# Encoder block on eight cores: one state product for both directions, another order where the projections begin, and weights let in between spilled reads

**Profile.** The page is one execution under the profiler, slowest core; times in us unless marked ns, Lnnn a source line. Parts: engine busy times, 40 slices in busy tenths (PEclk is TensorE's granted clock), DMA queues, the critical chain, the costliest instruction groups (busy, mean ns, idle before and its releaser), DMA issues.

```text
span 963.2 us, 10814 instructions; the slowest of 8 cores (952.9 to 963.2 us)
## 1 busy us (share of the span) xinstructions
PE 928.9 (96%) x4113; PEld 752.4 (78%) x4113; DVE 655.0 (68%) x741; ACT 446.1 (46%) x532; POOL 335.7 (35%) x242
## 2 busy tenths in 40 slices
PE   4799999999999999999999999998999999999997
PEld 3488888888888888887877888887778878858886
DVE  4988866657566666667866667667675537449976
ACT  6553343333333333336446655446533334449674
POOL 3222544444425434366768778870000000000000
PEclk9999999999999999999999999999999999999999
DMA  7025324323423233439762554304513255999992
GB/s 243 23 53 177 101 86 143 99 88 100 128 80 120 75 133 99 153 103 310 264 197 67 195 188 135 104 13 163 220 66 131 61 177 186 326 290 314 334 331 78
DMA packets 73379, 148.17 MB, mean 154 GB/s; under 512 B 5232, under 2 KB 37104, under 8 KB 68464
## 3 DMA queue, kind: packets, MB, share of 16 engines
q1 hardware_dynamic: 61008, 135.07, 43.0%
q10 hardware_dynamic: 12320, 12.42, 4.3%
HBM read 126.76 MB, written 20.71 MB: 153 GB/s over the span
## 4 chain that ended last, share of the span: by engine, by line
PE 82%; DMA 6%; DVE 5%; POOL 3%; ACT 2%; issue 2%; SPq 0%; ACTq 0%; DVEq 0%
PE ps L820 53%; PE ps L978 23%; PE ps L987 2%; POOL lo L2523 2%; DMA b_lo<-wout 2%; DMA x<-xT 1%; PE ps L1053 1%; DVE x L1881 1%; DVE a_lo L1863 1%; PE ps L1004 1%; DMA b_spill<-diff 1%; DMA t_lo<-b_spill 1%; ACT hi L1443 1%; DMA wt_raw<-w 1%; PE ps L1061 1%
## 5 line engine op out<-in xcount | busy, mean ns | idle before, releaser
L2001 DVE SCALAR_TENSOR_TENSOR x<-ps,x 128x512 f32<-128x512 f32 x140 | 94.5, 688 | 56.8 <-PE ps L820 55.6
L978 PE MATMUL ps<-wt_part,a_hi 128*128 128x512 f32 (+1 forms) x392 | 119.7, 386 | 2.0 <-ACT x_tok L1659 1.3
L2462 POOL TENSOR_TENSOR gb<-gb,rstd 128x512 f32<-128x512 f32 x21 | 45.8, 2182 | 161.1 <-DVE gb L1921 138.8
L978 PEld LDWEIGHTS ps<-wt_part,a_hi 128*128 128x128 f32 x392 | 72.2, 190 | 17.0 <-DVE wt_part L1844 1.4
L1844 DVE TENSOR_TENSOR wt_part<-wt_raw,wt_part 128x2048 fp32r<-128x2048 f32 (+1 forms) x33 | 73.8, 2254 | 15.2 <-ACT wt_part L1349 15.1
L978 PE MATMUL ps<-wt_part,a_lo 128*128 128x512 f32 (+1 forms) x200 | 76.1, 380 | 0.0
L820 PE MATMUL ps<-t_hi,hi 128*128 128x512 f32 x176 | 69.7, 396 | 3.5 <-DVE x L2001 3.1
L1349 ACT ACTIVATE wt_part<-wt_raw 128x2048 fp32r<-128x2048 f32 (+1 forms) x33 | 61.4, 1891 | 16.9 <-DMA wt_raw<-w 13.0
L820 PE MATMUL ps<-t_lo,hi 128*128 128x512 f32 x176 | 69.1, 393 | 0.0
L820 PE MATMUL ps<-t_hi,lo 128*128 128x512 f32 x176 | 69.0, 392 | 0.0
L820 PE MATMUL ps<-t_hi,hi_a 128*128 128x512 f32 x168 | 66.5, 396 | 1.4 <-ACT diff L1406 1.4
(11 more groups left out here) (369 smaller groups left out, 2261.4 us busy)
## 6 DMA issues: line engine op xcount, KB each, us to landing
wt_raw<-w SPq DMA_DIRECT2D x38, 1024.0 KB, 9.3
st_a<-win SPq DMA_DIRECT2D x21, 512.0 KB, 3.6
st_b<-win SPq DMA_DIRECT2D x21, 512.0 KB, 5.0
b_spill<-diff SPq DMA_DIRECT2D x41, 256.0 KB, 4.9
t_lo<-b_spill SPq DMA_DIRECT2D x20, 512.0 KB, 9.1
low_plain<-w SPq DMA_DIRECT2D x10, 1024.0 KB, 7.1
high_plain<-w SPq DMA_DIRECT2D x9, 1024.0 KB, 15.9
b_spill<-rawv SPq DMA_DIRECT2D x33, 256.0 KB, 5.0
```

What stands on the lines that cost most here:

```text
L978: mm = pe.matmul(to if units[b] < SOLID_UNITS else two(to), left[a], columns(units[b], start, n)[rows], start=first and part == 0, stop=la ...
L2001: dve.scalar_tensor_tensor(out=x[:, m, part], in0=ps[:, bank, :], scalar=0.5, in1=x[:, m, part], op0=ALU.mult, op1=ALU.add).then_inc(xacc, 1)
L2462: pool.tensor_tensor(gb[:, R], gb[:, R], rstd[:, R], ALU.mult).then_inc(g2_scaled, 1)
```

**Starting point.**

- median of 3 runs: 967.98 us (966.47 to 1016.64)
- the profiled execution: 965.03 us
- its span, slowest core (core 7): 963.2 us (other cores 952.9 to 959.4)
- busy: PE, PEld, DVE, ACT, POOL: 96%, 78%, 68%, 46%, 35% of the span
- granted TensorE clock, mean of the core: 0.990 (cores 0.989 to 0.995)
- HBM read, written: 126.76 MB, 20.71 MB
- chain that ended last: PE 82%, DMA 6%, DVE 5%, POOL 3%

**Reference program.**

```python
x = x + 0.5 * swiglu(rmsnorm(x, norm_ffn1), ffn1_w_in, ffn1_w_out)      # 2752 hidden features
h = rmsnorm(x, norm_mix)
q_r, k_r, v_r, g_r, q_a, k_a, v_a, gate_r, gate_a = split(h @ w_in)
# retention, 4 heads of 128, chunks of 128 tokens; one scan per direction, sum of both
#   state over the chunks before (or after) the own one: sum of decay * k^T v
y_ret = group_norm(retention(q_r, k_r, v_r)) * silu(g_r) @ w_ret_out
# attention, 8 query heads and 2 key heads of 64, window of 128 tokens to each side, a sink per head
y_att = window_attention(q_a, k_a, v_a, sink) @ w_att_out
x = x + (sigmoid(gate_r) * y_ret + sigmoid(gate_a) * y_att) @ w_out
x = x + 0.5 * swiglu(rmsnorm(x, norm_ffn2), ffn2_w_in, ffn2_w_out)
return rmsnorm(x, norm_final)
```

**Patch.**

- The state product. Before, the values of a far chunk were weighted twice, for the forward and the backward state, and one matmul per head and chunk moved 256 columns into an accumulator in PSUM. For each far chunk only one of the two directions has a weight other than zero. Now the values are weighted once by the sum of the two weights, the matmul moves 128 columns, and VectorE adds the product, times the side of the chunk (0 or 1), to a forward and a backward state in SBUF. The copy of the states by ScalarE goes away.
- Scores, probabilities and the value product are grouped by pairs of query heads from both key heads instead of by key head; matmuls on rows or columns 0 to 63 and 64 to 127 of TensorE's array alternate.
- In the out stage, for each chunk from the third, the sync engine waits after two of the seven spilled reads until the weights two steps ahead have landed.
- Where the projections begin: the low half of tile 0 stands after the fifth read of the last step and not after the second; the query product q_a comes ahead of the turned x and the column sums; the last two additions of squares come behind the low halves of tiles 1 and 2; tiles 4 and 5 are loaded earlier; the first keys no longer wait for the copy of x; banks are given out otherwise.

```diff
--- before
+++ after
@@ -84,7 +84,7 @@
-GROUPS = ["kv_a", "x_own", "q_a", "sums", "k0", "v0", "k1", "turn_ka", "turn_qa", "turn_k", "v1", "scores0",
+GROUPS = ["kv_a", "q_a", "x_own", "sums", "k0", "v0", "k1", "turn_ka", "turn_qa", "turn_k", "v1", "scores0",
           "k2", "state1", "v2", "turn_p0", "gate0", "k3", "state2", "v3", "scores1", "gate1",
@@ -713,6 +716,8 @@
                     for r in range(NPROD):
+                        if r == 2:
+                            sp.wait_ge(w2_loaded[0], weights_in(4 * (c - 1) + 2))
                         sp.wait_ge(khi, nth_split(c - 1, r))
@@ -749,12 +754,11 @@
             load_tile(3)
+            load_tile(4)
+            load_tile(5)
             sp.dma_start(dist[:, :, :], far).then_inc(dist_loaded, 16)
             sp.dma_start(side[:, :, :], near[:, 0:2 * CH].rearrange("p (c d) -> p c d", c=CH)).then_inc(dist_loaded, 16)
 
-            sp.wait_ge(acc_done, ADDS)
-            load_tile(4)
-            load_tile(5)
             load_tile(6)
@@ -1017,16 +1021,16 @@
+            begin("q_a")
+            pe.wait_ge(xacc, NPROD * NS)
+            project(2, "q_a").then_inc(group_done, 1)
             begin("x_own")
-            pe.wait_ge(xacc, NPROD * NS)
+            pe.wait_ge(acc_done, ADDS)
             for half in range(2):
-                mm = turn(6 + half, lambda j: x[:, 4 * half + j, 0:P], 4)
+                mm = turn(half, lambda j: x[:, 4 * half + j, 0:P], 4)
             mm.then_inc(group_done, 1)
-            begin("q_a")
-            project(1, "q_a").then_inc(group_done, 1)
             begin("sums")
-            pe.wait_ge(acc_done, ADDS)
-            column_sums(0, 0, of_rstd).then_inc(group_done, 1)
+            column_sums(7, 0, of_rstd).then_inc(group_done, 1)
@@ -1048,39 +1052,40 @@
                 pe.wait_ge(v_far_done, c)
+                need(pe, state_added, 2 * (c - 1))
                 for h in range(RH):
-                    at_col = 2 * P * (h % 2)
-                    mm = pe.matmul(ps[:, h // 2, at_col:at_col + 2 * P], k_tok[:, P * h:P * h + P], flat(v_far[:, h, :, :]),
-                                   start=c == 1 and h % 2 == 0, stop=c == CH - 1, skip_group_check=True)
+                    mm = pe.matmul(ps[:, 0, P * h:P * h + P], k_tok[:, P * h:P * h + P], v_far[:, h, :], start=True, stop=True)
                 mm.then_inc(group_done, 1)
 
-            def scores(kv):
-                begin(f"scores{kv}")
-                rows = slice(64 * kv, 64 * kv + 64)
-                for a in range(GRP):
-                    mm = pe.matmul(ps[:, 2 + a, 0:3 * P], qa_t[rows, a, :], ka_t[rows, :], start=True, stop=True)
+            def scores(g):
+                begin(f"scores{g}")
+                for a in range(2):
+                    for kv in range(2):
+                        rows = slice(64 * kv, 64 * kv + 64)
+                        mm = pe.matmul(ps[:, 2 + 2 * kv + a, 0:3 * P], qa_t[rows, 2 * g + a, :], ka_t[rows, :], start=True,
+                                       stop=True)
                 mm.then_inc(group_done, 1)
 
-            def turn_probs(kv):
-                begin(f"turn_p{kv}")
-                pe.wait_ge(p_done, kv + 1)
+            def turn_probs(g):
+                begin(f"turn_p{g}")
+                pe.wait_ge(p_done, g + 1)
                 for j in range(3):
                     mm = turn(2 + j, lambda a: probs[:, a, P * j:P * j + P], GRP)
                 mm.then_inc(group_done, 1)
 
 
 
+            keys(0)
             pe.wait_ge(x_tok_done, 1)
-            keys(0)
             values_of(0)
             pe.wait_ge(rope_term, roped("k0"))
             keys(1)
             begin("turn_ka")
             pe.wait_ge(rotated, turned("ka2"))
-            turn(2, lambda j: ka_tok[:, P * j:P * j + P], 3).then_inc(group_done, 1)
+            pe.wait_ge(va_done, 1)
+            turn(5, lambda j: ka_tok[:, P * j:P * j + P], 3).then_inc(group_done, 1)
             begin("turn_qa")
             pe.wait_ge(rotated, turned("qa"))
-            pe.wait_ge(va_done, 1)
             turn(3, lambda j: qa_tok[:, P * j:P * j + P], QA).then_inc(group_done, 1)
@@ -1128,10 +1133,12 @@
             pe.wait_ge(p_copied, 6)
-            for kv in range(2):
-                mine = slice(64 * kv, 64 * kv + 64)
+            for g in range(2):
                 for j in range(3):
-                    mm = pe.matmul(ps[mine, 5, :], va[:, j, mine], probs_t[kv][:, j, :], start=j == 0, stop=j == 2)
+                    for kv in range(2):
+                        mine, pair = slice(64 * kv, 64 * kv + 64), slice(2 * P * kv, 2 * P * kv + 2 * P)
+                        mm = pe.matmul(ps[mine, 5, 2 * P * g:2 * P * g + 2 * P], va[:, j, mine], probs_t[g][:, j, pair],
+                                       start=j == 0, stop=j == 2)
             mm.then_inc(group_done, 1)
@@ -1166,14 +1173,14 @@
             begin("y")
-            pe.wait_ge(copied, copy_of("states"))
+            pe.wait_ge(state_added, 2 * (CH - 1))
             pe.wait_ge(ret_p_done, 1)
             pe.wait_ge(q_decayed, 2)
             for h in range(RH):
                 cols_h = slice(P * h, P * h + P)
                 pe.matmul(ps[:, 2, cols_h], ret_p[:, h, :], v_own[:, cols_h], start=True, stop=False)
-                pe.matmul(ps[:, 2, cols_h], q_f[:, cols_h], states[:, h, 0, :], start=False, stop=False)
-                mm = pe.matmul(ps[:, 2, cols_h], q_b[:, cols_h], states[:, h, 1, :], start=False, stop=True)
+                pe.matmul(ps[:, 2, cols_h], q_f[:, cols_h], state_f[:, cols_h], start=False, stop=False)
+                mm = pe.matmul(ps[:, 2, cols_h], q_b[:, cols_h], state_b[:, cols_h], start=False, stop=True)
             mm.then_inc(group_done, 1)
@@ -1510,7 +1517,8 @@
                 act.wait_ge(acc_done, 2 + u)
-                act.activation(sq2[2 + u][:, h, :], x[:, m, (L, R)[h]], ACT.Square).then_inc(sq_half, 1)
+                to = ps[:, 6 + h, :] if u == 1 else sq2[2][:, h, :]
+                act.activation(to, x[:, m, (L, R)[h]], ACT.Square).then_inc(sq_half, 1)
@@ -1652,19 +1660,19 @@
                 tile_high(t)
-            act.wait_ge(group_done, ended("sums"))
-            root(ps[:, 0, 0:CH])
-
-            act.wait_ge(group_done, ended("x_own"))
-            act.activation(x_tok[:, :], slot(6), ACT.Copy).then_inc(x_tok_done, 1)
+            act.wait_ge(acc_done, ADDS - 1)
             tile_high(4)
             tile_high(5)
+            act.wait_ge(group_done, ended("sums"))
+            root(ps[:, 7, 0:CH])
+
+            act.activation(x_tok[:, :], slot(0), ACT.Copy).then_inc(x_tok_done, 1)
+            tile_high(6)
             act.activation(lg[:, :], decay_in, ACT.Exp).then_inc(decay_exp, 1)
             act.wait_ge(rinv_done, BY_TOKEN)
             for j, c in enumerate(WIN):
                 v = act.activation(va[:, j, :], ps[:, 3 + j, P:2 * P], ACT.Copy, scale=rinv[:, c:c + 1])
             v.then_inc(va_done, 1)
-            tile_high(6)
@@ -1699,9 +1706,12 @@
                 to = (sig_r, sig_a)[i // 2][:, 4 * (i % 2):4 * (i % 2) + 4, :]
+                if i % 2 == 1:
+                    act.wait_ge(state_added, 2 * (2 if i == 1 else CH - 1))
                 act.activation(to, heads(ps[:, bank_of(f"gate{i}"), :]), ACT.Sigmoid, scale=rinv_own).then_inc(sig_done, 1)
 
             exps(0)
+            tile_high(8)
             copy_probs(0)
@@ -1737,8 +1747,6 @@
             act.activation(g_tok[:, :], ps[:, bank_of("g"), :], ACT.Silu, scale=rinv_own).then_inc(g_silu, 1)
-            act.wait_ge(group_done, ended(f"state{CH - 1}"))
-            act.activation(states[:, :, :, :].rearrange("p h d n -> p (h d n)"), slot(0), ACT.Copy).then_inc(copied, 1)
             root_ahead()
@@ -2029,7 +2037,8 @@
                 dve.wait_ge(acc_done, n)
-                dve.tensor_tensor(two(rstd[:, :]), two(rstd[:, :]), sq2[2 + u], ALU.add).then_inc(acc_done, 1)
+                squared = ps[:, 6:8, :] if u == 1 else sq2[2]
+                dve.tensor_tensor(two(rstd[:, :]), squared, two(rstd[:, :]), ALU.add).then_inc(acc_done, 1)
@@ -2074,7 +2083,7 @@
                             a_low_half(1, XK[(n - 4) // 2], KT + (n - 4) // 2, n % 2)
-                        if s == NS - 1 and n == 4:
+                        if s == NS - 1 and n == 5:
                             tile_low(0)
@@ -2083,8 +2092,6 @@
                     a_low(1, XK[j], KT + j)
-                for u in range(2):
-                    add_tile(u)
             def ffn():
@@ -2185,16 +2192,31 @@
                 dve.wait_ge(group_done, ended(f"v{c}"))
-                for d in range(2):
-                    v = dve.tensor_tensor(v_far[:, :, d, :], heads(ps[:, bank_of(f"v{c}"), :]),
-                                          v_w[:, c, d, :].unsqueeze(2).to_broadcast([P, RH, P]), ALU.mult)
-                v.then_inc(v_far_done, 1)
+                dve.tensor_tensor(v_far[:, :, :], heads(ps[:, bank_of(f"v{c}"), :]),
```

(57 more changed lines are left out.)

**Forecast.** The prediction took TensorE, busy for 96% of the span, to bound the kernel. Its terms summed to 18 us for the profiled core and about 14 for others; it took 16 off and predicted 952 us, range 945 to 961.

**Outcome.** Run time went down by 1.7%.

| | before | after |
|---|---|---|
| median | 967.23 us (4 runs, 965.89 to 1016.64 us) | 949.71 us (4 runs, 948.49 to 950.18) |
| ratio to before | | 0.9828, 95% interval 0.9801 to 0.9855 |
| span of the cores, profiled execution | 952.9 to 963.2 us, middle 956.0 | 940.3 to 947.7 us, middle 943.4 |
| slowest core | 7 | 4 |

By the medians the kernel is 17.5 us faster, by the ratio 16.6 us (14.0 to 19.2). "Middle" is the median over the eight cores.

What follows compares the result with a forecast made beforehand.

Steps and rivals of the forecast that it cites:

- State products: Projections: fifty-six state matmuls narrowed from 256 to 128 columns, about 0.1 us less each, 5.9 us in all.
- Scores and values of paired heads: Projections: if paired heads overlap on TensorE, two score groups of 2.84 us lose 2.7 us, the value product about 1 us.
- Additions on VectorE stay hidden: Projections: seven pairs of additions, net some 5 us, spread over 120 us with VectorE busy little more than half.
- the case for a slower kernel: Projections: additions delay key rotations and weight splits, TensorE's clock falls, spilled reads come late: 972 us; slower by over 2% 0.02.
- Start of the projections: Where projections begin: 1.27 us and 0.7 us of waiting go; the slow clock behind them may stay.
- the two waits: Start of the projections: 1.27 us for the copy of x and 0.7 us before the query product go.
- The read held up by a weight split: End of out stage: 2.63 us idle behind a 2.29 us VectorE split, plus 1.4 us slow clock; about 4 us go.
- Weights let in between the reads: Weights between spilled reads remove the 2.39 us wait at 507 us and its slow stretch, 3 to 4 us.
- the wait at 507 us: TensorE's 2.39 us wait, with a slow stretch 3 to 4 us; other cores hardly show it.
- The sum: All terms together: 18 us for this core, about 14 for cores without the wait at 507 us.
- a middle way between the slowest core and the others: Whole kernel: 16 us taken off, given 18 us for this core and about 14 for cores without the 507 us wait.
- the missed clock: Start of the projections: the slow clock behind the waits may stay, since the tiny column sums stay; no gain counted.

**Why the prediction was right in size, and which steps missed.**

The time is 949.71 us; the forecast was 952 us, between 945 and 961. The main cause is that TensorE, which has no idle time in the projections from the turned keys on in either kernel, got 9.2 us less to do there. By the timelines the stretch from the turned keys to the value product fell from 82.38 to 76.39 us, and the one from there to y from 45.78 to 42.54 us. The narrower state products are the largest part of it: some 5.8 us.

**State products, forecast 5.9 us: right.** Eight passes of 256 columns started 0.215 us apart, eight of 128 columns start 0.11 us apart: 1.72 against 0.89 us for each of seven chunks. (The fifty-six "matmuls" of the forecast are the recorded passes of 28 matmuls.) With every narrow product issued twice, the two stretches grew by 6.1 us and the ratio to the kernel before from 0.9828 to 0.9888, which is 5.8 us.

**Scores and values of paired heads, forecast 2.7 and about 1 us: right in size, for a reason that was only half seen.** A score group fell from 2.84 to 1.56 us, so two gave 2.6 us; the value product gave 0.7 us of its stretch. The reason given was that neighbouring matmuls on different halves of the array overlap. They do, but with the heads put one after the other in a group the scores still took 1.57 us, and the value product 0.5 us more (3.29 against 2.81): by the spacing of the starts, TensorE began a matmul for the idle half although others stood ahead of it. The gain of the scores comes from having both key heads in one group. The Trainium skill says in "TensorE: Matmul & The Clock Gate", in the section on packing small matmuls, that matmuls on different row groups run at the same time and start about 4 ns apart. The trace agrees on the overlap, with starts 6 to 14 ns apart. The section also says that matmuls start strictly in program order; the starts recorded with the heads not alternated (in pairs 13 to 14 ns apart, where one half alone needs 0.32 us from pass to pass) do not fit that, and here the measurement decides.

**Additions on VectorE stay hidden: right.** The forecast gave them some 5 us net of VectorE's time. From the turned keys to the second feed-forward VectorE was busy for 86.25 us before and 91.05 us after, 4.8 us more, while TensorE was busy all of the time (core 7, before and after):

```profile
703.60:864.60 161.00, 161.00 (x700) 122.71 (x699) 86.25 (x112) 65.80 (x95) 0.00 (x0) 1.00 0.54 181
688.80:840.60 151.80, 151.80 (x712) 117.41 (x711) 91.05 (x119) 64.86 (x94) 0.00 (x0) 1.00 0.58 190
```

The columns are the length, the busy time of TensorE's matmuls, its weight loads, VectorE, ScalarE and GpSimd, the granted clock, the DMA share and GB/s. So the case for a slower kernel, in which the additions hold up the key rotations and the chunks wait, did not come.

**Start of the projections: the wait was right, the clock was missed.** The forecast took 2.0 us for the two waits and left the slow clock where it was, since the tiny column sums stay. The stretch up to the first keys gave 2.3 us, and the next one 1.9 us more, because the keys now start at 2.4 GHz. The column sums alone were not the cause. With only the wait for the copy of x put back, an idle time of 1.27 us or more returned and in seven of eight cores several matmuls behind it ran at 1.2 GHz (granted clock 0.50), with 1.6 us lost in the middle core, though the sums stand at the same place in both. The idle time alone is not shown to be the cause either: one of 1.52 to 1.76 us in the last out step, with no such sums ahead of it, had no slow stretch behind it in thirteen of thirteen cores (seven of the kernel before, six of the run with the old place of the weight split). The Trainium skill tells, in the part on the clock gate of the same page, that the gate follows how busy the engine has been and that the moment of the change varies from run to run. The trace agrees: with the wait put back, the slow stretch began with the first or second matmul behind it in some cores and some six matmuls later in others, and in one core there was none.

**The read held up by a weight split: right in cause, more than twice too large for seven of eight cores.** In the last out step a read of TensorE's sums stood behind a weight split of 2.29 us on VectorE. The forecast took 4 us from core 7 for that: 2.6 us idle and 1.4 us of slow clock. It counted them for the other cores too. Seven other cores lost about 1.8 us there (a distance of 1.95 to 2.09 us in place of 0.23), and no slow stretch followed. With the split alone put back, all eight cores had the gap again, at 1.91 to 2.40 us, and two had slow matmuls after it.

**Weights let in between the reads: right for the wait at 507 us, its worth open.** The forecast was that a 2.39 us wait of TensorE at 507 us goes with its slow stretch, 3 to 4 us for core 7 and hardly anything elsewhere. The new wait of the sync engine added alone to the kernel before gave a ratio of 0.9976 (0.9960 to 0.9992), 2.3 us (0.8 to 3.9). No core then idled at step 6 of the out stage, where core 7 had idled 2.39 us. But other waits grew in the 50 us ahead of it: summed over all eight cores, what the starts of TensorE lost in the first 75 us of the out stage came to 31.9 us in place of 31.4. The forecast had no term for that. The times show a gain and this one pair of profiles does not, so what the new wait is worth is not settled. The Trainium skill says in "DMA: Bandwidth & Descriptors", section on queues, rings and completion order, that the sync engine and ScalarE own a queue row each on the same 16 DMA engines, which take turns between the rows. The trace fits in part: with weights issued by ScalarE at 487 us among spilled reads of the sync engine, GpSimd waited up to 6.4 us for weights in core 7, but with five of the seven reads held back it still waited up to 7.3 us in core 4.

**The sum.** The forecast's own terms add up to 18.6 to 19.6 us with the wait at 507 us and to 15.6 us without it, where it wrote 18 and 14. Measured were 16.6 us by the ratio (14.0 to 19.2). The stretches from kv_a to the second feed-forward gave 13.4 us, the read 1.8 us and the weights 2.3 us, 17.5 us in all, within that interval. That the total came out so near is partly luck: the oversized read (4 us against 1.8) and the missed clock (1.9 us) offset each other, and the forecast had taken a middle way between the slowest core and the others. In the profiled pair alone the middle core was 12.6 us earlier. There the out stage gave only 0.4 us in the middle core, though the gap of its last step was gone, since other waits of its first steps grew; the input products of the first feed-forward, which the change does not touch, took 1.3 us longer (400.6 against 399.3 us); and the slowest core lost 1.1 us near the end, most of it in a wait that no core of the kernel before had. What makes the waits in the first steps of the out stage and near the end come and go from core to core stays open.

**What to carry to other kernels.**

Where the profile shows TensorE without idle time, a float32 product that moves half the columns is worth its own halved time, and work for an engine with free time may pay for it. Price it by start-to-start distance in the timeline, not by busy time. For waits, read every core before sizing a term: the wait in the slowest core was 1.5 times the typical one, and the slow clock behind it was in that core alone. Small matmuls that use half of the array belong in one group with those of the other half; where six passes of one half stood together, alternating them was worth another 0.5 us.

**What the runs showed of the hardware.**

- TensorE let matmuls on one half of the array start ahead of earlier ones on the other: with four passes on rows 0 to 63 followed by four on rows 64 to 127, the starts were recorded in pairs 13 to 14 ns apart, and eight passes took 1.57 us, against 2.84 us for eight passes on one half. (Which pass belongs to which half is worked out from the spacing.) In the value product of the kernel before, with six passes for one half of the columns followed by six for the other, starts were at 0, 480, 909, 915, 1339 and 1394 ns: by the spacing, the second half began beside the third pass of the first, not at once.
- An idle time of 1.27 us or more behind 1.84 us of one-column matmuls was followed by 1.2 GHz in seven of eight cores, after 1.5 us at full clock in core 6; the same 1.84 us without the idle time was followed by full clock in all eight. Behind matmuls of 512 columns, idle times of 1.52 to 1.76 us were followed by full clock in thirteen of thirteen cores, and those of 1.89, 2.01 and 2.63 us by 1.2 GHz.
